# ScalarE copies the turned queries ahead of the tenth mixer stage's cast instead of behind it

## The edit

ScalarE waits for the turned queries and copies them in turn 5 of its loop, ahead of the cast of stage 9 (the tenth), instead of in turn 6, behind that cast. Nothing else changes.

```diff
@@ def mixer(j), ScalarE @@
                 if j == 1:
                     act.wait_ge(cq_gained, 1)
                     act.copy(cqh[:], cqt[:]).then_inc(cq_hi, 1)
-                if j == 6:
+                if j == 5:
                     act.wait_ge(q_turned, 1)
                     for n in range(2):
                         act.copy(qnt[:, n * 4 * ROWS:(n + 1) * 4 * ROWS],
                                  bank(B_QNT[n])[:, 0:4 * ROWS]).then_inc(qnt_moved, 1)
```

## The program it belongs to

```python
def hybrid_mixer(x, positions, w_in, q_norm_g, w_uq, kv_norm_g, w_ukv, conv_w, w_out):
    h = jnp.einsum('bsd,de->bse', x, w_in)
    c_q, c_kv, k_r, gate_b, gate_c, x_c = jnp.split(h, IN_SPLITS, axis=-1)
    q = jnp.einsum('bsr,re->bse', rms_norm(c_q, q_norm_g), w_uq)
    q_nope, q_rope = q[..., :MLA_NOPE_DIM], q[..., MLA_NOPE_DIM:]      # per head: 128 and 64
    kv = jnp.einsum('bsr,re->bse', rms_norm(c_kv, kv_norm_g), w_ukv)
    k_nope, v = kv[..., :MLA_NOPE_DIM], kv[..., MLA_NOPE_DIM:]
    attn_out = causal_block_attention(q_full, k_full, v)
    conv_out = gate_b * causal_dwconv(gate_c * x_c, conv_w)
    return jnp.einsum('bse,ed->bsd', jnp.concatenate([attn_out, conv_out], -1), w_out)

def reference(x, ...):
    mix = hybrid_mixer(x, ...)
    x = layer_norm(DEEPNORM_ALPHA * x + mix, ln1_g, ln1_b)
    ffn = conv_ffn(x, w_gate_up, ffn_conv_w, w_down)
    return layer_norm(DEEPNORM_ALPHA * x + ffn, ln2_g, ln2_b)
```

## Baseline

| | |
|---|---|
| time, median of three | 612.52 us |
| the profiled execution's own time | 612.02 us |
| span of its slowest core (7) | 610.2 us |
| busy share of TensorE, VectorE, ScalarE (core 7) | 92%, 85%, 67% |
| HBM read on core 7 | 197.64 MB, 325 GB/s over the span |
| DMA share on core 7, 165 to 170, 170 to 175, 175 to 180 us | 0.74, 0.02, 0.84 |
| DMA share on core 7, 190 to 400 us | 1.00 |
| granted clock on core 7, 86 to 89, 89 to 94, 94 to 98, 98 to 101.2 us | 1.00, 0.64, 0.60, 1.00 |
| granted clock on core 0, the same stretches | 1.00, 0.64, 0.60, 1.00 |

### Its profile

One profiled execution on the slowest core, in us unless ns is written; L12 is line 12 of the kernel. 1 busy time (PEld: TensorE's weight loads), 2 busy tenths in 40 slices (PEclk: granted clock), 3 DMA queues, 4 the chain that ended last, 5 costly groups with the idle time before them and its releaser, 6 DMA issues.

```text
span 610.2 us, 6614 instructions; the slowest of 8 cores (603.0 to 610.2 us)
## 1 busy us (share of the span) xinstructions
PE 563.6 (92%) x2591; PEld 360.7 (59%) x2591; DVE 517.3 (85%) x473; ACT 409.3 (67%) x342; POOL 0.2 (0%) x4
## 2 busy tenths in 40 slices
PE   7899989999999979999999999989898899889683
PEld 6885665466765545665666666555655455556452
DVE  4697977756768989999998999888897888989987
ACT  4559864744567677687767777767666676666674
POOL 0000000000000000000000000000000000000000
PEclk9999998999999999999999999999899999999998
DMA  8999999999959999999999999999999999999992
GB/s 272 319 340 338 347 328 335 343 343 340 310 174 332 344 342 345 347 313 339 344 347 342 350 318 344 343 346 344 345 320 349 330 350 344 342 330 331 347 322 79
DMA packets 30591, 198.59 MB, mean 325 GB/s; under 512 B 3531, under 2 KB 4572, under 8 KB 7454
## 3 DMA queue, kind: packets, MB, share of 16 engines
q1 hardware_dynamic: 30272, 197.91, 95.9%
q10 hardware_dynamic: 288, 0.26, 0.1%
HBM read 197.64 MB, written 0.52 MB: 325 GB/s over the span
## 4 chain that ended last, share of the span: by engine, by line
DMA 36%; PE 34%; DVE 20%; ACT 5%; SPq 2%; issue 2%; DVEq 0%; ACTq 0%
PE psum L539 26%; DMA raw<-in_w_gate_up 16%; DVE wl L394 15%; DMA raw<-in_w_down 8%; DMA raw_more<-in_w_gate_up 5%; DMA raw<-in_w_mix 5%; ACT wh L389 4%; SPq L481 2%; DMA raw<-in_x_all 2%; PE psum L671 1%; PE psum L647 1%; PE psum L838 1%; DVE y L1392 1%; PE psum L631 1%; PE psum L648 1%
## 5 line engine op out<-in xcount | busy, mean ns | idle before, releaser
L394 DVE TENSOR_TENSOR wl<-raw,wh 128x2048 fp32r<-128x2048 f32 (+4 forms) x184 | 376.0, 2062 | 77.1 <-ACT wh L389 75.8
L389 ACT CAST wh<-raw 128x2048 fp32r<-128x2048 f32 (+4 forms) x184 | 314.7, 1726 | 141.2 <-PE psum L539 54.7
L539 PE MATMUL psum<-wh,x1h 128*66 128x512 f32 x352 | 139.6, 397 | 6.5 <-DVE wl L394 4.8
L539 PE MATMUL psum<-wl,x1h 128*66 128x512 f32 x352 | 138.6, 394 | 0.0
L539 PE MATMUL psum<-wh,x1l 128*66 128x512 f32 x352 | 137.7, 391 | 0.0
L838 PE MATMUL psum<-wh,acts 128*128 128x512 f32 x172 | 71.9, 418 | 9.2 <-DVE wl L394 9.0
L539 PEld LDWEIGHTS psum<-wh,x1h 128*66 128x66 f32 x352 | 48.0, 136 | 46.4 <-issue 8.5
L838 PE MATMUL psum<-wl,acts 128*128 128x512 f32 x172 | 68.9, 401 | 0.0
L539 PEld LDWEIGHTS psum<-wh,x1l 128*66 128x66 f32 x352 | 48.1, 137 | 33.2
L539 PEld LDWEIGHTS psum<-wl,x1h 128*66 128x66 f32 x352 | 48.0, 136 | 29.5
L539 PE MATMUL psum<-wh,xth 128*66 128x512 f32 (+1 forms) x160 | 64.3, 402 | 0.0
(11 more groups left out here) (182 smaller groups left out, 418.9 us busy)
## 6 DMA issues: line engine op xcount, KB each, us to landing
raw<-in_w_gate_up SPq DMA_DIRECT2D x76, 1024.0 KB, 30.0
raw<-in_w_down SPq DMA_DIRECT2D x35, 1024.0 KB, 32.3
raw<-in_w_mix SPq DMA_DIRECT2D x24, 1024.0 KB, 32.2
raw<-in_w_out SPq DMA_DIRECT2D x14, 1024.0 KB, 17.9
raw_more<-in_w_gate_up SPq DMA_DIRECT2D x12, 1024.0 KB, 31.8
raw_more<-in_w_down SPq DMA_DIRECT2D x6, 1024.0 KB, 30.8
raw<-in_w_q SPq DMA_DIRECT2D x4, 1024.0 KB, 24.6
raw<-in_w_uq SPq DMA_DIRECT2D x3, 1024.0 KB, 32.1
```

The source lines that it names most:

```text
L389: nc.scalar.copy(wh[:, s % SPLIT, a:b], raw_of(s)[:, a:b]).then_inc(split_hi, 1)
L394: nc.vector.tensor_tensor(wl[:, s % SPLIT, a:b], raw_of(s)[:, a:b], wh[:, s % SPLIT, a:b].bitcast(F32), ALU.subtract).then_inc(split_lo, 1)
L539: ins = pe.matmul(dst, v(k), w[:, k, :], start=(first and k == 0 and q == 0), stop=(last_ and k == 3 and q == 2))
```

## A guess before measuring

TensorE was taken as the pace where the change acts, VectorE's copy as the cap. The slowest span would go from 610.2 to core 4's 609.2 - 0.56 = 608.6 us, 1.6 us off; forecast 611.0 us, range 609.8 to 612.6.

## Measured

The kernel needs nearly the same time, 0.42% less.

Over seven runs the changed kernel took 610.19 us (609.32 to 610.63), over seven runs beside them the kernel before 612.52 us (610.6 to 614.62). The ratio is 0.9958, 95% interval 0.994 to 0.9976: faster by 0.42%, which of 612.5 us is 2.6 us (1.5 to 3.7). Some executions run in a slower state, with a lower granted clock on one half of the chip; every median and ratio in this document is of the others. The profiled execution took 610.19 us, and its slowest core, now core 3, has a span of 608.4 us.

A forecast was written before the change was run, and what follows sets the result against it.

The forecast's parts named there:

- the copies fit into ScalarE's idle time ahead of the tenth stage's cast: ScalarE, core 7: the 0.65 us of copies move to 85.10, end at 85.75; the cast still starts at 85.97.
- the latent products start at once: TensorE, core 7: latent-query products can start at 86.59, saving 1.93 us of idle time ahead of them.
- VectorE's copy of the latent queries does not move and sets how much is kept: Ahead of the first scores: copy paced by weights' arrival; core 4 keeps only 0.56 us of its 1.0 us gap.
- a shift of the scores reaches the end through the restart of the loads: Scores to end: spans are scores' start plus 507 to 509.4 us; values' end releases weight loads after idle DMA.
- the slowest core becomes core 4: Whole span: core 4 becomes slowest, near 609.2 - 0.56 = 608.6 us against 610.2 now, 1.6 us off.
- perhaps another 1.5 us: Core 7, latent products and next stage's first products: extra saving, as they ran at a granted clock near 0.6.
- 3.4 had been given as the most it could keep: First scores: core 7 can keep up to 3.4 us; core 0 up to 4.2, core 2 0.14, core 6 0.3.
- the sum: Slowest core's span, 610.2 us now, becomes core 4's 609.2 less 0.56, near 608.6: 1.6 us off.
- The way to the other side: Scores, cores 0 and 7: wait up to 1.7 us moves there, clock falls, 613.8 us; chance of slower 0.06.

## Afterwards

### Why the prediction was right, and what it sized wrong

It forecast 611.0 us (609.8 to 612.6), a gain of 1.5 us; measured were 610.19 us and a gain of 2.6 us by the ratio (1.5 to 3.7).

The main cause: TensorE no longer stands idle for 0.3 to 2.5 us ahead of the latent-query products, so the first scores start earlier, above all on the cores where that idle time had been followed by a fall of the granted clock to half. A fall costs 3.2 to 4.8 us (12.3 to 13.9 us from the first latent product to the first scores, instead of 9.1). It was there on 5 of 16 cores in two profiles of the kernel before. After the change it was on none of 8, nor on any of the 16 cores of two variants that are the changed kernel up to the scores. What is won at the scores reaches the end, because the loads that wait for the heads' value products start again as much earlier.

- That the copies fit into ScalarE's idle time ahead of the tenth stage's cast: right. On core 7 they run from 85.07 to 85.72 us, and the cast starts at 86.27, still on the arrival of its weights, as on all eight cores.
- That the latent products start at once: right, on all eight cores the idle time ahead of them is gone.
- That VectorE's copy of the latent queries does not move and sets how much is kept: right. It ended at 97.43 us before and at 97.42 after the change, by the cores' mean. That it stands still because the arrival of weights paces it is only half of the reason: on core 3, the slowest after the change, VectorE had no idle time from 90.30 us to the end of the copy at 99.01, so there its own work is the pace, and on five others it waited only 0.2 to 0.7 us for a cast ahead of the last low part. Afterwards the scores start 0.1 us behind that copy on all eight cores, after 0.6 to 2.2 us of idle time; with the copy moved one turn forward they started with no idle time, 0.80 us earlier by the cores' mean. A further gain in time could not be told from nothing (ratio 0.9951 against 0.9958).
- That a shift of the scores reaches the end through the restart of the loads: right, and the strongest evidence is a pair. 5.1 us of useless matmuls ahead of the products that release the loads cost 5.6 us; the same matmuls just behind them cost nothing that can be told from zero (ratio 0.996, interval 0.9946 to 0.9975, against 0.9958). A shift below 1 us was not followed that far: with the copy moved one turn forward the restart came 0.87 us earlier, and the mean span was 606.8 us against 606.2.
- That the slowest core becomes core 4, whose clock had not fallen, at 609.2 - 0.56 = 608.6 us: the size came out, the core did not. The slowest was core 3 at 608.4 us, whose scores had started at 95.33 us before, the earliest of all, and now at 99.11. Which core is late changes from one execution to the next, so that the two figures agree to 0.2 us is in part luck.
- That the fall of the clock is worth "perhaps another 1.5 us" on core 7, over the latent products and the next stage's first products: the place is right, the price was too small. The clock stood at 0.50 from 90.41 to 97.24 us, and the way to the scores took 12.33 us instead of 9.13, so the fall cost 3.2 us, more than the idle time ahead of it. Core 7 kept 3.1 us (scores at 100.86, then 97.76), where 3.4 had been given as the most it could keep.
- That price is not in the sum, which is the difference between core 7's span and core 4's less 0.56 us. For the two profiles the sum holds: the slowest span went from 610.2 to 608.4 us, 1.8 us where 1.6 were expected. What it left out is that one profile does not stand for the kernel before: in it the two cores with a fall had spans only 0.2 and 1.0 us longer than core 4's, and a second profile, on another chip, had a core whose scores started at 104.25 us, 13.93 us after its first latent product, with the clock at 0.50 for 10.25 us. An execution lasts as long as its slowest core, and the runs of before spread accordingly, 610.6 to 614.6 us against 609.3 to 610.6 after. On the 11 cores whose clock had not fallen the scores started 0.1 to 1.0 us behind VectorE's copy, and 0.1 is the least seen: order alone could win at most 0.9 us there.

The two profiles of before also give an estimate of how the gain divides at the scores. Over their 16 cores the scores start 1.48 us behind VectorE's copy, and 0.10 after the change. If the five cores with a fall are given the 9.13 us of the others, but no scores less than 0.10 us behind the copy, 1.48 becomes 0.45. By this estimate about 1.0 of the 1.4 us won there is the clock and about 0.35 the order.

Two runs bear on the clock apart from the order. With the latent products held back in the changed kernel until the tenth stage's low part was done, TensorE was idle for 2.3 to 3.9 us, the clock fell on seven cores of eight, and the kernel lost 5.6 us against the changed one. That holds a later start of the products too, 3.7 us by the mean; the clock alone is seen in two cores of that run that started them at 89.22 and 89.51 us, the first with its clock at 1.00 and the second at 0.50: their scores started 5.0 us apart. With the copies left behind the cast and 0.7 us of useless matmuls put into the idle time, the clock fell on one core, and the ratio to the kernel before was 0.9973 (0.9946 to 0.9999), although the latent products started no earlier (88.77 us by the mean, against 88.68 and 88.71). That is support and not proof, as the interval nearly reaches 1. The Trainium skill, in "TensorE: Matmul & The Clock Gate", section "HAM oscillation — how this bites in real kernels", describes this pattern: TensorE waits for a DMA between two groups of matmuls, and the next group starts at half the clock. The traces here agree on the kind of thing, but the waits of its example are about 3 to 5 us, and here waits of 0.9 to 2.5 us were followed by a fall as well.

The way to the other side that the prediction named, that the wait moves to the scores and the clock falls there, exists. It was not in the profile of the changed kernel, but in the two variants with 5.1 us of useless matmuls much further on it was, on 4 of 16 cores, behind 1.9 to 2.2 us. Three of these cores took about 1.6 us longer from the scores to the restart of the loads than undisturbed cores of the same run, and one 3.1 us. It did not outweigh the win.

What stays open: how the 2.6 us of the whole kernel divide between order and clock, since the number of cores hit changes from one execution to the next and the estimate above is of the cores' mean at the scores, and what decides whether a wait of 1.6 us is followed by a fall, which it was on two cores and was not on four.

### What to carry to other kernels

When one engine's small copy stands behind a large operation that waits for a DMA, look at whether the copy's own input is there earlier: it may fit into the idle time ahead of the large operation and cost nothing. Read off, on every core, the next condition of the consumer, because it caps what is kept. And price an idle stretch of TensorE by what comes behind it on all cores as well as by its length: here 1.6 to 2.5 us of waiting cost another 3.2 to 4.8 us of half clock on about a third of the cores, and the slowest core is the metric.

### What the runs showed of the hardware

- The length of the wait alone did not decide whether the granted clock fell. Ahead of the latent products it fell behind 0.9, 1.6, 1.6, 1.8, 1.9 and 2.5 us on six cores, and stayed at 1.00 behind 1.6 us on four others and behind 2.3 us on another. With the latent products held back it fell on all seven cores that waited 2.5 to 3.9 us.
- Behind the shorter waits it fell only within the latent products that followed: on core 7 of the kernel before the wait ran from 86.59 to 88.53 us, and the clock fell at 90.41. Behind the longer ones it could fall during the wait: on core 3 of the kernel with the products held back the wait ran from 85.11 to 89.05 us, and the clock fell at 87.41.
- The half clock stood for 6.83 us on core 7 of the kernel before, and the way to the scores took 3.2 us longer. It stood for 10.25 us on the worst core of the second profile, and the way took 4.8 us longer.
- 5.1 us of TensorE's work more behind the restart of the loads left no mark on the end (0.02%, with an interval of about 0.2% either way), although TensorE was busy without a gap there, 35.0 of the 35 us from 165 to 200 on core 4 of that run. The stream of weights was full behind it, with a DMA share of 1.00 from 190 to 400 us on the same core.
